# Dealing a prompt's 128 expert rows per token anew between two stages: 16 instead of 8 per projection tile, 16 instead of 24 per attention tile

## The edit

The number of pairs in a chunk becomes 16 in the projection and 8 in the attention; the total stays 4 x 16 + 8 x 8 = 128 for each prompt tile. In the projection VectorE's order becomes: three dots ahead of the first rotation, then a dot and an add in turn, the add three rows behind the dot, five of each between the two rotations and eight of each behind the copies, then the last three adds. GpSimd's order is the same as before, with longer loops. At the end of the attention the last adds are split 5, 2, 1 instead of 8, 2, 2.

```diff
-PROJ_CHUNK, ATT_CHUNK = 8, 12
+PROJ_CHUNK, ATT_CHUNK = 16, 8
 assert 4 * PROJ_CHUNK + 8 * ATT_CHUNK == PH * TOPK
...
-                def side_rows(order):
-
-                    for what in order.split() if side else ():
-                        if what[0] == "d":
-                            rows.dot_row(dve, b, i, int(what[1]))
-                        elif more:
-                            rows.add_row(dve, *before, int(what[1]))
+                def side_rows(downs, ups):
+
+
+                    for k in range(PROJ_CHUNK) if side else ():
+                        if k in downs:
+                            rows.dot_row(dve, b, i, k)
+                        if k - 3 in ups and more:
+                            rows.add_row(dve, *before, k - 3)
+
+                def last_ups():
+                    for k in range(PROJ_CHUNK - 3, PROJ_CHUNK) if side and more else ():
+                        rows.add_row(dve, *before, k)
 
                 before = (1 - b, i if b else i - 1)
-                side_rows("d0 d1 d2 d3")
+                side_rows(range(0, 3), ())
...
                     if g == 0:
                         if more:
                             rows.weigh(dve, chain, *before)
-                        side_rows("u0 u1 d4 d5")
+                        side_rows(range(3, 8), range(0, 5))
...
-                side_rows("u2 u3 d6 u4 d7 u5 u6 u7")
+                side_rows(range(8, PROJ_CHUNK), range(5, PROJ_CHUNK - 3))
+                last_ups()
                 chain.close()
...
-            add_rows(0, 8)
+            add_rows(0, 5)
             mix(last)
-            add_rows(8, 10)
+            add_rows(5, 7)
             layer_norm(last)
-            add_rows(10, ATT_CHUNK)
+            add_rows(7, ATT_CHUNK)
```

## The computation

```python
def _peer(h, w_query, sub_keys, expert_down, expert_up):
    ...
        idx = i1 * N_KEYS + i2
        gate = jax.nn.softmax(best_s, axis=-1)
        u = expert_down[idx]
        act = jax.nn.gelu(jnp.einsum('thkd,td->thk', u, hc).astype(jnp.float32), approximate=False)
        wgt = (gate * act).astype(hc.dtype)
        return jnp.einsum('thk,thkd->td', wgt, expert_up[idx])
```

## The kernel as it stood

| what | us |
|---|---|
| time, median of 3 runs | 4952.87 (4950.18 to 4970.2) |
| the profiled execution, its own time | 4968.85 |
| its span in the trace | 4967.0 |
| busy in it: TensorE matmul | 3551.2 (71%) |
| busy in it: VectorE | 3124.3 (63%) |
| busy in it: GpSimd | 2627.8 (53%) |
| busy in it: ScalarE | 828.4 (17%) |

### Its profile

How to read it: one execution, slowest core, us unless ns; L and a number is a source line. 1 busy time by engine, 2 the same in 40 slices (tenths; PEclk the granted TensorE clock), 3 DMA queues, 4 the chain that set the end, 5 groups by cost and what they waited for, 6 DMA issues and landing times. The chain is left out here.

```text
span 4967.0 us, 42559 instructions
## 1 busy us (share of the span) xinstructions
PE 3551.2 (71%) x10274; PEld 1853.0 (37%) x10274; DVE 3124.3 (63%) x7027; ACT 828.4 (17%) x1623; POOL 2627.8 (53%) x2632
## 2 busy tenths in 40 slices
PE   8866786677777737676867777676767677676766
PEld 1534443454445523333333333333333333333332
DVE  1228555577788856657566666657666666657664
ACT  0222110343344411101010101101011101001110
POOL 0000344455555626666666665666666665666665
PEclk9778898678888868888888888888888888888888
DMA  8321676877776769999999999999999999999997
GB/s 293 136 82 59 209 241 229 300 260 254 261 259 242 268 256 356 361 350 348 346 358 342 351 363 335 361 347 347 349 359 339 355 356 345 355 343 370 342 353 293
DMA packets 436053, 1499.70 MB, mean 302 GB/s; under 512 B 47316, under 2 KB 67796, under 8 KB 433620
## 3 DMA queue, kind: packets, MB, share of 16 engines
q0 software_dynamic: 368640, 1342.34, 73.6%
q1 hardware_dynamic: 51928, 128.60, 7.0%
q10 hardware_dynamic: 15360, 27.53, 1.5%
HBM read 1464.96 MB, written 33.33 MB: 302 GB/s over the span
## 5 line engine op out<-in xcount | busy, mean ns | idle before, releaser
L1657 PE MATMUL e_acc<-e_up,e_diag 128*128 128x512 f32 x4096 | 1929.6, 635 | 829.9 <-DVE e_diag L1588 829.9
L1574 DVE CUSTOM_DVE_ANT_0 e_down<-e_down,e_h_ps 128x1024 f32<-128x1024 f32 x1024 | 1248.9, 1221 | 1012.8 <-DMA e_down<-in_down,e_idx 968.5
L1657 PEld LDWEIGHTS e_acc<-e_up,e_diag 128*128 128x128 f32 x4096 | 831.3, 205 | 1888.1 <-issue 1847.4
L1507 POOL DMA_INDIRECT e_up<-in_up,e_idx x1024 | 1003.8, 980 | 778.3 <-PE e_acc L1657 602.0
L1507 POOL DMA_INDIRECT e_down<-in_down,e_idx x1024 | 961.7, 939 | 403.9 <-issue 306.6
L272 POOL DMA_INDIRECT w_in_a<-in_up,a_idx_up x192 | 224.2, 1168 | 271.6 <-DVE sums L303 216.3
L544 PE MATMUL p_acc<-w_in_a,p_h1t 128*128 128x512 f32 x640 | 294.3, 620 | 46.0 <-DVEq L465 45.9
L1207 ACT COPY e_q<-e_q_ps 128x256 f32<-128x256 f32 x64 | 23.8, 372 | 1654.5 <-PE e_q_ps L1184 1654.5
L1050 PE MATMUL a_turn<-ident_sb,a_prob 128*128 128x128 f32 x784 | 155.5, 342 | 190.6 <-ACT a_prob_t L794 184.3
L303 DVE SCALAR_TENSOR_TENSOR sums<-w_in_a,a_wgt,sums 128x1024 f32<-128x1024 f32 x192 | 263.1, 1370 | 30.0 <-DMA w_in_a<-in_up,a_idx_up 23.2
L288 DVE CUSTOM_DVE_ANT_0 w_in_a<-w_in_a 128x1024 f32<-128x1024 f32 x192 | 238.8, 1263 | 41.6 <-DMA w_in_a<-in_down,a_idx_down 41.4
(11 more groups left out here) (206 smaller groups left out, 3571.4 us busy)
## 6 DMA issues: line engine op xcount, KB each, us to landing
wm<-in_w_mod SPq DMA_DIRECT2D x12, 2048.0 KB, 9.1
w_in_a<-in_w_in SPq DMA_DIRECT2D x4, 4096.0 KB, 19.0
e_down<-in_down,e_idx POOLq DMA_INDIRECT x1024, 6.5
e_up<-in_up,e_idx POOLq DMA_INDIRECT x1024, 6.1
w_in_a<-in_w_query SPq DMA_DIRECT2D x1, 8192.0 KB, 27.6
p_xt<-in_x_t SPq DMA_DIRECT2D x10, 512.0 KB, 3.2
scratch_qt<-p_qk_t ACTq DMA_DIRECT2D x10, 512.0 KB, 3.1
a_q_t<-scratch_qt SPq DMA_DIRECT2D x20, 256.0 KB, 6.6
```

The lines of the kernel that those rows point to most:

```text
L1507: pool.indirect_dma_start(ring, None, table, bass.IndirectOffsetOnAxis(ap=index, axis=0)).then_inc(landed, 16)
L1574: nc.vector.tensor_tensor_reduce(row, row, h2_ps[:], 1.0, 0.0, ALU.mult, ALU.add, dots[b][:, s:s + 1]).then_inc(dotted, 1)
L1657: mm = nc.tensor.matmul(acc[:, c * 512:(c + 1) * 512], diag[b][:, s, :], up[:, s % RING, c * 512:(c + 1) * 512], start=start and s == 0, s ...
```

## Timing with the edit

Run time went up by 4.1%.

The changed kernel takes 5164.11 us (median of four runs, 5158.51 to 5168.97) against 4959.92 us of the kernel before, taken beside it: a ratio of 1.0411, 95% interval 1.0383 to 1.0439. It is slower by about 204 us. The prediction was 5175 us, within 5080 to 5280.

A forecast was written before the change was run, and what follows sets the result against it. VectorE's own order of work was taken to set the pace in the sample's projection, with waits coming from GpSimd's order. 4953 + 320 (projection) - 100 (attention) = 5173, predicted as 5175 us, range 5080 to 5280.

The forecast's parts named there:

- The main cause: Sample's projection: down gather k, issued behind a held-up up gather, waits for add k-5; about 5.6 us a row against 2.5.
- 83 us for a projection tile: Sample's projection: following sixteen rows through gives about 83 us a tile, 40 more than now.
- +320 us for the projection: Sample's projection: seven tiles cost 280 us more, the first tile and sixteen closing adds some 40 more.
- -100 us for the attention: Sample's attention: eight pairs fewer free 21 us of VectorE a tile, credited at 12 us, 100 us over eight tiles.
- The strongest way to the other side: Early gathers: projection tile 47 us, some +50 in all; attention -170; total about 4830 us; faster given 0.05.

## Afterwards

### Why the prediction was right

The prediction said 5175 us as 4953 + 320 (projection) - 100 (attention). The measured parts are +295 and -101, and the time is 5164 us. The kernel is slower because the eight pairs moved into each projection tile cost more there than they free in the attention: about half of the 295 us is VectorE's own work on them (156 us), the other half its waiting for down rows whose gathers GpSimd issues too late (141 us). With the gathers issued in the order in which VectorE uses the rows, the changed kernel takes 192 us less. The kernel before gains 71 us by the same repair, so of the 201 us between the two kernels (5164 against 4963, the kernel before as measured beside the experiments) about 121 come from the late gathers, and 80 stay when neither kernel has them.

**The main cause, a down gather queued behind an up gather that is held back by VectorE's adds: right.** That was the prediction's mechanism. GpSimd issues down and up gathers in turn, and with rings of four slots up gather k may not go out before add k-4 (rows are numbered within a chunk). The new VectorE order leaves one dot and one add between the add that lets a down gather go and the dot that needs its row; in the trace the dot came 7.7 and 7.9 us after that add. VectorE's wait for down rows rose from 118.4 to 259.8 us. When the gathers alone were issued in VectorE's order, the wait was 45.8 us and the kernel took 4971.84 us, 192 less than the changed one, though the rows took longer to land (median 6.1 instead of 5.6 us). When VectorE's order alone was altered, each add right behind its dot, and GpSimd's left, the wait was 53.7 us and the time 4978.6 us (one run). So with the same rings and the same transfers it was how the two engines' orders met that cost the time; whether deeper rings would have hidden it was not tried. The Trainium skill, on the page "PSUM — Partial Sum Buffer", section "Engine vs sequencer instructions", states that the queues of ScalarE, VectorE and GpSimd are strictly first in, first out. The trace agrees: the gather of down row 5 left at 665.10, behind an up gather released at 662.85, while its own slot had been free since 655.7.

**83 us for a projection tile: right.** The copies of the turned keys, one in each tile, are 83 us apart in the middle tiles of the changed kernel and 42.6 apart before. A stall and the two rows behind it took 10.4 us where 11.2 was worked out. VectorE waited 35 us a tile for down rows (180.5 us in 5.1 tiles); what the predicted 83 leave beside 40 us of dots and adds and 7 of the rest is 36.

**+320 us for the projection: 25 too many.** Seven tiles were counted at 40 us more each, and 40 us for the first tile and the closing adds. From the second tile's copy of the keys to the eighth's, six steps, there are 488 us against 257: +231 where six times 40 make 240, since the last two steps were shorter (80 and 76 us). The step from the first copy to the second was 20 us longer and the stretch behind the last copy 44 us longer: 64 us where the remaining 80 had been counted.

**-100 us for the attention: right in size.** Eight dots and eight adds fewer, 21 us of VectorE a tile, were credited with 12. The stage fell by 101 us over eight tiles; with the attention's part of the change alone (and the 32 pairs that this leaves over not worked off) it fell by 106. The reason given was that the heads with 1,024 keys lean on TensorE and keep part of the 21 us. No run took the two kinds of heads apart, so that stays open. What the prediction did not count is TensorE's clock: its mean over the stage rose from 0.79 to 0.85 of full speed, and the same 2872 matmuls were busy for 630 us instead of 677. By TensorE's own time 46 of the 101 us are these shorter matmuls, and 55 are less idling. That 12 us a tile came out is in part luck.

**The strongest way to the other side, rows that land early enough: it has a price now, and it is not a gain.** This way had the projection at +50 us, the attention at -170 and the kernel at about 4830 us. With the changed kernel's gathers in VectorE's order a middle tile took 51 to 57 us (the copies of the keys start at 647.68, 698.26, 755.31, 810.10 and 860.63), not far from the 47 us of arithmetic that the prediction named. But the projection was 102 us longer than before, the attention 93 shorter (828 against 921 us), and the kernel came out level with the one before (ratio 1.0008). Against the kernel before with its gathers in VectorE's order too (4891.61 us) the new split still costs 80 us. With 8 pairs a tile VectorE's rows fit beside TensorE's 262 us of matmuls in a stage of 289 us. With 16 the stage takes 458 us, of which VectorE works 361 and waits 72 for gathered rows, while the attention gains only 84 (912 against 828 us).

### What to carry to other kernels

Where one engine issues gathers into two rings and another empties them, write both orders side by side: in these traces a gather went out no earlier than every one queued before it, so a ring with room does not help a row that stands behind a full one. Count the consumer's work between the operation that lets a gather go and the one that needs its row, and compare it with the time from the first to the row's landing: here two operations of 1.25 us did not cover 7.7 us, and with eight the wait fell from 259.8 to 53.7 us. And before work is dealt from one stage to another, ask which engine sets the pace of the stage that takes it: the same 8 pairs cost about 20 us of VectorE a tile in both stages, but the attention gave back only about 13 of them.

### What had not been expected

The prediction had read the same wait in the kernel before, 16 us a tile, but had not asked what it would be worth to take it away there. With GpSimd's issue order alone altered, that kernel took 4891.61 us, a ratio of 0.9858 (0.9832 to 0.9884), 71 us less, and its projection fell from 356 to 289 us. That is the fastest complete kernel of this case.

Gathers under a heavier load landed nearly as fast. With the order put right in the changed kernel the projection's DMA share rose from 0.69 to 0.90 and the rate from 230 to 327 GB/s; the median landing of the down rows went only from 5.6 to 6.1 us. The Trainium skill, page "DMA: Bandwidth & Descriptors", section "Anatomy of one DMA — SWDGE (gpsimd) path", gives 2.0 us plus the bytes at 436 GB/s; for a gather of 512 KB that is an estimate of 3.2 us. The traces show a minimum of 4.4 and a median of 5.6 to 6.1 us for these down rows, and the measurement decides.

In the projection TensorE's mean granted clock was lower the more TensorE idled. It was 0.89 of full speed before (busy 279 of 356 us), 0.72 in the changed kernel (297 of 651), 0.81 there with the order put right (295 of 458), and 0.95 in the kernel before with the order put right (262 of 289). These are means between the clock's two levels, 1.2 and 2.4 GHz. For the same 744 matmuls TensorE was busy 18 us longer in the changed kernel's projection than before, against 295 us by which the stage grew.
